# The high weight half in one 512-column matmul, and the bank's two halves added by VectorE

## The chip, the cores and the metric

The kernel runs on one core of a Trainium2 chip. The metric is the device time of one execution in microseconds. In the text TensorE is the engine of the matmuls, VectorE is also called DVE, ScalarE ACT, GpSimd POOL.

## The reference

Three layers are computed on a sequence of 256 tokens with 2048 features, in fp32. The first has a pool mixer, a gated delta rule (six heads), an LRU mixer and a convolutional FFN; the other two have three attention branches each, whose outputs are weighted by gates and summed. What matters here is that nearly all of the work is a matrix product of 256 tokens with fp32 weights:

```python
proj = h @ w_in[l]                                  # first layer, way in
x = x + mixed @ w_out[l]
up = h @ w_up; gate, val = jnp.split(up, 2, axis=-1)
gate = causal_dwconv(gate, conv_w)
x = x + (jax.nn.gelu(gate) * val) @ w_down
u = h @ w_in                                        # each of the two hybrid layers: q, k, v, z, gates
```

In the hybrid layers three branch outputs, each multiplied with its weights, are scaled by a sigmoid of their gate, summed, and multiplied with the output weights.

## The kernel before

All activations lie transposed: 128 features on the partitions, 256 tokens in the free dimension, 16 such tiles for 2048 features. fp32 accuracy comes from a split: weights and activations are each a high half (the value rounded to fp32r) and a low half (the rest). A product is high x high, plus high weight x low activation, plus low weight x high activation. An activation tile is kept as 512 columns, the high half in columns 0 to 255 and the low half behind it.

The weights stream through in *units*. A unit is one block of 128 output features with its 16 tiles of 128 x 128 (2048 columns); branch projections have units of 8 tiles (1024 columns). There are 484 units of 16 tiles and 100 of 8 in this form, and 16 that are cut into several small products (the second stage of the latent projections). SyncE loads a unit into one of four raw buffers (`load_unit`); ScalarE writes the high half `w_hi` (`split_hi`, line 156) in two parts, 3/8 and 5/8 of it, when the unit two before is done; VectorE writes the low half `w_lo = raw - w_hi` (`split_lo`, line 161), part by part; `unit` or `unit_tiles` on TensorE multiplies, three matmuls of 256 columns per tile, into one of two PSUM banks. `unit_done` counts finished units. Units alternate between the two banks and between the two buffers of `w_hi` and `w_lo`.

Every engine works its instructions off in order, and the order is written out by hand: for each unit, VectorE's and ScalarE's code first splits the unit that comes next, then does the work of the stage that this unit belongs to (`hooks`, `side`), then what takes the unit's result out of its bank. The four units of a loop body are b = 0 to 3.

Stages of the first layer: delta rule with the pool mixer's way in (`mix`, in which `filler` puts two tiles of a unit between small dependent matmuls), LRU blocks (`blocks`), W_out (`way_out`), then three times an FFN up half (32 units: gate and value alternate) and a down half (16 units). In the up half, for a gate unit, ScalarE copies the bank with the convolution's last weight (line 641), VectorE adds two shifted terms that it reads from the bank (line 999), ScalarE applies gelu (line 644); for the value unit VectorE multiplies it from the bank (line 1008), ScalarE rounds the product (line 651), VectorE keeps the rest (line 1011).

Stages of each hybrid layer: latent projections (8 units), attention A (`pair_body`), attention B (`head_body`, 8 heads of 4 units, with a rotation that ends at line 1753 before the scores of line 1982), gated sum A, attention C, gated sums B and C (`comb_body`: 16 pairs per branch, a 16-tile unit for the gate, whose sigmoid ScalarE takes from bank 0 in line 1662, and an 8-tile unit that VectorE multiplies from bank 1), and the output projection. In W_out, FFN down and the output projection VectorE adds the bank to `x`.

Of the kernel before, what the change touches and what calls it, by code (L numbers as in the profile page):

```python
# [9 lines left out]
ALU = mybir.AluOpType  # L10
ACT = mybir.ActivationFunctionType
LN_EXP = "natural_log_exp_and_others"

P = 128
# [38 lines left out]
for _name, _n in (("pre", KT), ("cq", 4), ("ckv", 2), ("aq_n", 1), ("aq_r", 1), ("ak_n", 1), ("ak_r", 1),  # L53
# [8 lines left out]
                     "norm_sq", "norm_mm", "tile_sq", "tile_sq2", "tile_mm", "norm_r", "norm_t", "norm_hi", "norm_lo")  # L62
# [46 lines left out]
def build_program(nc, t, out):  # L109

    with ExitStack() as ctx:
# [56 lines left out]
        def unit(pe, n, b, act_of, outs, ready=None):  # L168

            total = sum(g[2] for g in outs)  # L170
            pe.wait_ge(S["lo_done"], 8 * n + 2 * b + 1)
            for o, t0, nt, start, stop in outs:
                for k in range(t0, t0 + nt):
                    if k == first_tiles(total):
                        pe.wait_ge(S["lo_done"], 8 * n + 2 * b + 2)
                    if ready is not None:
                        ready(k)
                    a_hi, a_lo = act_of(k)
                    c = slice(k * P, (k + 1) * P)
                    pe.matmul(o, w_hi[:, b % 2, c], a_hi, start=start and k == t0, stop=False)  # L180
                    pe.matmul(o, w_hi[:, b % 2, c], a_lo, start=False, stop=False)  # L181
                    last = pe.matmul(o, w_lo[:, b % 2, c], a_hi, start=False, stop=stop and k == t0 + nt - 1)  # L182
            last.then_inc(S["unit_done"], 1)

        def unit_tiles(pe, n, b, act_of, o, k0, k1):

            for k in range(k0, k1):
                if k in (0, first_tiles(KT)):
                    pe.wait_ge(S["lo_done"], 8 * n + 2 * b + (1 if k == 0 else 2))
                a_hi, a_lo = act_of(k)  # L190
                c = slice(k * P, (k + 1) * P)
                pe.matmul(o, w_hi[:, b % 2, c], a_hi, start=k == 0, stop=False)
                pe.matmul(o, w_hi[:, b % 2, c], a_lo, start=False, stop=False)
                last = pe.matmul(o, w_lo[:, b % 2, c], a_hi, start=False, stop=k == KT - 1)
            if k1 == KT:
                last.then_inc(S["unit_done"], 1)

        def of(buf, base=0):
            return lambda k: (buf[:, base + k, 0:SEQ], buf[:, base + k, SEQ:2 * SEQ])
# [78 lines left out]
def first_block(nc, t, ctx, S, g):  # L278
    sb, at_least = g["sb"], g["at_least"]
    load_unit, split_hi, split_lo, split_lo_part, unit, unit_tiles, of = (  # L280
        g[k] for k in ("load_unit", "split_hi", "split_lo", "split_lo_part", "unit", "unit_tiles", "of"))
# [6 lines left out]
    with ExitStack() as scope:  # L288
# [84 lines left out]
        def _(pool):  # L373
# [19 lines left out]
            for k in range(4):  # L393
                if k == 3:
                    pool.wait_ge(S["z_copied"], 1)
# [1866 lines left out]
```

## Time and profile before

| | |
|---|---|
| median of 3 runs | 3694.28 us (3692.65 to 3694.87) |
| profiled execution, first to last instruction | 3692.1 us |
| busy: TensorE / VectorE / ScalarE / GpSimd | 96% / 54% / 51% / 4% |
| mean granted clock of TensorE | 0.980 |
| moved by DMA | 584 MB, 158 GB/s in the mean |

The profiled execution shows no time of its own beside its span of 3692.1 us. Busy times of matmuls overlap, so the distance between starts tells the pace, not the duration of one. A granted clock of 1.00 is 2.4 GHz, 0.50 is 1.2 GHz.

In the rows below, a timeline gives start and duration in us, engine, line, operation, output and inputs, and in brackets the idle time before it with its releaser. The table by stage gives from:to and length in us, then busy us (instructions) of TensorE's matmuls, its weight loads, VectorE, ScalarE and GpSimd, the granted clock, DMA's share and GB/s. A group gives its count, then busy us, mean ns of one, and the idle time before with its releasers.

### The profile page before, as it was taken

How to read it: one execution, taken by the hardware profiler on the slowest of the kernel's cores; microseconds unless marked ns; L12 is line 12 of the kernel's file. 1: busy time of each engine (PE TensorE's matmuls, PEld its weight loads, DVE VectorE, ACT ScalarE, POOL GpSimd, SP SyncE). 2: the span in 40 equal slices, each digit the busy share in tenths (PEclk: the TensorE clock that was granted, in tenths of full speed). 3: DMA queues.
4: the chain of work that ended last, by engine and by line, in shares of the span. 5: the costliest groups of instructions: out<-in, count | busy, mean ns of one | idle time of the engine just before them, and what ended most of it. 6: DMA issues, size and time to landing. Idle time of an engine off the chain costs nothing.

```text
span 3692.1 us, 74435 instructions
## 1 busy us (share of the span) xinstructions
PE 3530.3 (96%) x28202; PEld 3442.9 (93%) x28202; DVE 2005.9 (54%) x3133; ACT 1877.3 (51%) x2994; POOL 142.5 (4%) x159
## 2 busy tenths in 40 slices
PE   8999699999999998999999999998999999999999
PEld 7888699999999997899899999998899999999999
DVE  5666445555555545556544555555566644555554
ACT  4444635535534444655545764444565555773443
POOL 0000000000000003000000100000000000110000
PEclk8999899999999998999999999999999999999999
DMA  4223344555555543344345435553434345444554
GB/s 156 103 91 127 109 161 171 182 181 173 182 180 180 182 162 130 121 148 151 130 171 192 173 136 186 188 189 139 140 141 152 135 156 194 171 152 171 184 192 148
DMA packets 89888, 584.03 MB, mean 158 GB/s; under 512 B 10400, under 2 KB 10784, under 8 KB 27552
## 3 DMA queue, kind: packets, MB, share of 16 engines
q1 hardware_dynamic: 88272, 577.54, 44.1%
q0 software_dynamic: 1488, 4.72, 0.4%
q8 instruction: 88, 1.44, 0.2%
q14 instruction: 40, 0.33, 0.0%
HBM read 580.12 MB, written 2.10 MB: 158 GB/s over the span
## 4 chain that ended last, share of the span: by engine, by line
PE 56%; ACT 2%; issue 2%; DVE 1%; DVEq 0%; DMA 0%; ACTq 0%; SPq 0%
PE bank L180 17%; PE bank L182 17%; PE bank L181 17%; PE m L1982 1%; ACT w_hi L156 1%; PE m L1969 1%; PE m L2001 0%; PE m L2010 0%; PE m L234 0%; DVE tn L256 0%; PE m L1984 0%; PE m L2046 0%; PE m L1991 0%; PE m L2012 0%; PE m L2011 0%
## 5 line engine op out<-in xcount | busy, mean ns | idle before, releaser
L161 DVE TENSOR_TENSOR w_lo<-raw,w_hi 128x768 fp32r<-128x768 f32 (+5 forms) x1202 | 1346.4, 1129 | 1047.4 <-ACT w_hi L156 1045.3
L180 PE MATMUL bank<-h,w_hi 128*128 128x256 f32 x5808 | 1677.6, 289 | 45.9 <-DVE h L263 25.4
L181 PE MATMUL bank<-h,w_hi 128*128 128x256 f32 x5808 | 1653.6, 285 | 0.0
L182 PE MATMUL bank<-h,w_lo 128*128 128x256 f32 x5808 | 1653.4, 285 | 0.0
L156 ACT ACTIVATE w_hi<-raw 128x768 fp32r<-128x768 f32 (+5 forms) x1202 | 1107.5, 972 | 167.2 <-PE bank L182 163.7
L180 PEld LDWEIGHTS bank<-h,w_hi 128*128 128x128 f32 x5808 | 1124.8, 194 | 57.3 <-issue 31.6
L181 PEld LDWEIGHTS bank<-h,w_hi 128*128 128x128 f32 x5808 | 1125.9, 194 | 3.0 <-issue 1.4
L182 PEld LDWEIGHTS bank<-h,w_lo 128*128 128x128 f32 x5808 | 1124.7, 194 | 0.0
L180 PE MATMUL bank<-mid,w_hi 128*128 128x256 f32 x1376 | 395.5, 287 | 9.1 <-DVE mid L1930 6.1
L182 PE MATMUL bank<-mid,w_lo 128*128 128x256 f32 x1376 | 386.3, 281 | 0.0
L181 PE MATMUL bank<-mid,w_hi 128*128 128x256 f32 x1376 | 384.9, 280 | 0.0
L180 PE MATMUL bank<-mixed,w_hi 128*128 128x256 f32 x1024 | 298.3, 291 | 22.2 <-DVE mixed L945 16.1
L181 PE MATMUL bank<-mixed,w_hi 128*128 128x256 f32 x1024 | 289.0, 282 | 0.0
L182 PE MATMUL bank<-mixed,w_lo 128*128 128x256 f32 x1024 | 287.4, 281 | 0.0
L180 PEld LDWEIGHTS bank<-mid,w_hi 128*128 128x128 f32 x1376 | 260.1, 189 | 10.8 <-issue 6.5
L181 PEld LDWEIGHTS bank<-mid,w_hi 128*128 128x128 f32 x1376 | 260.3, 189 | 0.9
L182 PEld LDWEIGHTS bank<-mid,w_lo 128*128 128x128 f32 x1376 | 259.5, 189 | 0.0
L1662 ACT ACTIVATE sgy<-bank 128x256 f32<-128x256 f32 x96 | 36.8, 384 | 389.8 <-PE bank L182 389.8
L180 PEld LDWEIGHTS bank<-mixed,w_hi 128*128 128x128 f32 x1024 | 194.9, 190 | 26.9 <-DVE mixed L945 16.5
L181 PEld LDWEIGHTS bank<-mixed,w_hi 128*128 128x128 f32 x1024 | 195.1, 191 | 3.7 <-issue 3.4
L182 PEld LDWEIGHTS bank<-mixed,w_lo 128*128 128x128 f32 x1024 | 195.3, 191 | 0.0
L226 ACT ACTIVATE sqx<-x 128x256 f32 x64 | 26.8, 419 | 239.0 <-DVE x L1951 115.5
(350 smaller groups left out, 3229.7 us busy)
## 6 DMA issues: line engine op xcount, KB each, us to landing
raw<-in_w SPq DMA_DIRECT2D x485, 1024.0 KB, 4.8
raw<-in_w_br SPq DMA_DIRECT2D x96, 512.0 KB, 4.2
raw<-in_w_uq SPq DMA_DIRECT2D x8, 768.0 KB, 4.3
raw<-in_w_ukv SPq DMA_DIRECT2D x8, 512.0 KB, 3.3
bias_t<-in_bias POOLq DMA_DIRECT2D x16, 192.0 KB, 2.9
x<-in_x SPq DMA_DIRECT2D x4, 512.0 KB, 6.5
raw<-in_w_kr SPq DMA_DIRECT2D x4, 512.0 KB, 3.5
out_x<-x SPq DMA_DIRECT2D x1, 2048.0 KB, 6.4
```

The source lines that it names most:

```text
L156: act.activation(w_hi[:, b % 2, c], raw[:, b, c], ACT.Copy).then_inc(S["hi_done"], 1)
L161: dve.tensor_tensor(w_lo[:, b % 2, c], raw[:, b, c], w_hi[:, b % 2, c].bitcast(F32), ALU.subtract).then_inc(S["lo_done"], 1)
L180: pe.matmul(o, w_hi[:, b % 2, c], a_hi, start=start and k == t0, stop=False)
L181: pe.matmul(o, w_hi[:, b % 2, c], a_lo, start=False, stop=False)
L182: last = pe.matmul(o, w_lo[:, b % 2, c], a_hi, start=False, stop=stop and k == t0 + nt - 1)
L226: act.activation(sqx[:, b % 2, 0:SEQ].unsqueeze(1), x[:, k, :], ACT.Square).then_inc(S["tile_sq"], 1)
L1662: act.activation(sg[:, b // 2, :], bank[0][:, 0:SEQ], ACT.Sigmoid).then_inc(S["bank0"], 1)
L1969: pe.matmul(m[0][:, :], sums, sq.rearrange("p k s -> p (k s)"), start=True, stop=True).then_inc(S["h_ss"], 1)
L1982: mm = pe.matmul(m[3 + c][:, a:b], q[:, tok], qk[:, 2, 0:b - a], start=True, stop=br != BR_A)
```

## The change

A tile's high weight half is loaded once and meets the whole 512 columns of the activation tile in one matmul into the whole bank: columns 0 to 255 get high x high, 256 to 511 get high x low. The low weight half meets the high activation half and is added to columns 256 to 511. The result of a unit is then the sum of the two halves of the bank. VectorE forms it with a `tensor_reduce` over a view with the two halves innermost (`gather`) and writes it to SBUF, where everything that read the bank now reads; in W_out, FFN down and the output projection it adds the two halves to `x` one after the other instead (`add_to_x`). The units cut into small products keep the old form (`unit_pieces`).

```diff
+        def wide_tile(pe, o, b, k, act, start, stop):
+            c = slice(k * P, (k + 1) * P)
+            pe.matmul(o[:, :], w_hi[:, b % 2, c], act, start=start, stop=False)
+            return pe.matmul(o[:, SEQ:2 * SEQ], w_lo[:, b % 2, c], act[:, 0:SEQ], start=False, stop=stop)
...
-                    pe.matmul(o, w_hi[:, b % 2, c], a_hi, start=start and k == t0, stop=False)
-                    pe.matmul(o, w_hi[:, b % 2, c], a_lo, start=False, stop=False)
-                    last = pe.matmul(o, w_lo[:, b % 2, c], a_hi, start=False, stop=stop and k == t0 + nt - 1)
...
+        def halves(o):
+            return o[:, :].rearrange("p (v s) -> p s v", v=2)
+
+        def gather(dve, n, b, out):
+            dve.wait_ge(S["unit_done"], 4 * n + b + 1)
+            dve.tensor_reduce(out, halves(bank[b % 2]), AXIS.X, ALU.add).then_inc(S[f"bank{b % 2}"], 1)
+
+        def add_to_x(dve, n, b, ft, T):
+            o = bank[b % 2]
+            dve.wait_ge(S["unit_done"], 4 * n + b + 1)
+            dve.tensor_tensor(x[:, ft, :], x[:, ft, :], o[:, SEQ:2 * SEQ].unsqueeze(1), ALU.add).then_inc(S["x_half"], 1)
+            dve.wait_ge(S["x_half"], T + 1)
+            dve.tensor_tensor(x[:, ft, :], x[:, ft, :], o[:, 0:SEQ].unsqueeze(1), ALU.add).then_inc(S[f"bank{b % 2}"], 1)
```

In the FFN's up half (ScalarE, then VectorE):

```diff
-                        act.wait_ge(S["unit_done"], 4 * n + 2 * s + 1)
+                        act.wait_ge(S["bank0"], 2 * n + s + 1)
                         act.wait_ge(S[f"ff_prod{s}"], third * 8 + i)
-                        act.activation(fg[:, s, :], bank[0][:, 0:SEQ], ACT.Copy,
+                        act.activation(fg[:, s, :], sig[:, s, :], ACT.Copy,
...
                         split_lo(dve, n, 2 * s + 1)
+                        dve.wait_ge(S["fconv"], 2 * pair)
+                        gather(dve, n, 2 * s, sig[:, s, :])
                         dve.wait_ge(S["ftap0"], pair + 1)
...
-                        dve.wait_ge(S["unit_done"], 4 * n + 2 * s + 2)
+                        dve.wait_ge(S[f"ff_prod{s}"], third * 8 + i)
+                        gather(dve, n, 2 * s + 1, sig[:, 2 + s, :])
                         dve.wait_ge(S["ff_gelu"], pair + 1)
                         dve.wait_ge(S[f"ff_hi{s}"], third * 8 + i)
-                        dve.tensor_tensor(fp[:, s, :], fg[:, s, :], bank[1][:, 0:SEQ], ALU.mult).then_inc(S[f"ff_prod{s}"], 1)
+                        dve.wait_ge(S["bank1"], 2 * n + s + 1)
+                        dve.tensor_tensor(fp[:, s, :], fg[:, s, :], sig[:, 2 + s, :], ALU.mult).then_inc(S[f"ff_prod{s}"], 1)
```

In the gated sums (ScalarE, then VectorE):

```diff
-                        act.wait_ge(S["unit_done"], 4 * n + b + 1)
-                        act.wait_ge(S["bank1"], 2 * (n - N_FIRST) + b // 2 - 1)
-                        act.activation(sg[:, b // 2, :], bank[0][:, 0:SEQ], ACT.Sigmoid).then_inc(S["bank0"], 1)
+                        emptied(n, b)
+                        act.activation(sg[:, b // 2, :], sg[:, b // 2, :], ACT.Sigmoid).then_inc(S["gate"], 1)
...
                     if b % 2 == 0:
+                        dve.wait_ge(S["gated"], C - s)
+                        gather(dve, n, b, sg[:, s, :])
                         continue
-                    s = b // 2
-                    dve.wait_ge(S["bank0"], 2 * (n - N_FIRST) + s + 1)
-                    dve.wait_ge(S["unit_done"], 4 * n + b + 1)
+                    gather(dve, n, b, yt[:, s, :])
+                    dve.wait_ge(S["gate"], C + 1)
+                    dve.wait_ge(S["bank1"], 2 * n + s + 1)
```

In the attention branches B and C VectorE gathers each unit after its hooks, waiting first for what ScalarE's copy waited for; ScalarE's copies out of the bank fall away and its squares and exponentials read SBUF:

```diff
                     split_lo(dve, n + (b + 1) // 4, (b + 1) % 4)
                     hooks(b)
+                    if b < 2:
+                        dve.wait_ge(S["qk_n"], 2 * T - 2 if br == BR_B and isinstance(i, int) and i == 0 and b == 0 else 2 * T)
+                    elif b == 2:
+                        dve.wait_ge(S["v_tr"], v_no(l, br, i))
+                    else:
+                        dve.wait_ge(S["z_silu"], T)
+                    gather(dve, n, b, pre[:, (0, 3, 5, 7)[b], :])
```

The delta rule gets one `collect(i, b)` (a gather) per unit at steps 1, 5, 9 and 14 of its head (`head_side`), the pool mixer and the LRU blocks likewise, and their taps read the gathered copy. The banks are counted by two semaphores, `bank0` and `bank1`, throughout.

## Rows read from the trace of the kernel before

**Rows 1.** The page: span, TensorE's busy time, chain that ended last by line.

```profile
span 3692.1 us, 74435 instructions
...
PE 3530.3 (96%) x28202; PEld 3442.9 (93%) x28202; DVE 2005.9 (54%) x3133; ACT 1877.3 (51%) x2994; POOL 142.5 (4%) x159
...
PE bank L180 17%; PE bank L182 17%; PE bank L181 17%; PE m L1982 1%; ACT w_hi L156 1%; PE m L1969 1%; PE m L2001 0%; PE m L2010 0%; PE m L234 0%; DVE tn L256 0%; PE m L1984 0%; PE m L2046 0%; PE m L1991 0%; PE m L2012 0%; PE m L2011 0%
```

**Rows 2.** Busy time by stage: delta rule, FFN up, down, B, C, gated sum.

```profile
71.00:330.00 259.00, 238.59 (x1876) 224.44 (x1875) 162.79 (x325) 117.28 (x238) 22.14 (x26) 1.00 0.28 98
...
834.00:1020.00 186.00, 184.84 (x1539) 184.46 (x1537) 106.38 (x128) 101.42 (x126) 0.00 (x0) 1.00 0.52 180
1020.00:1114.00 94.00, 91.97 (x768) 91.97 (x768) 46.27 (x49) 32.60 (x33) 0.00 (x0) 0.98 0.52 180
...
1583.00:1808.00 225.00, 223.51 (x1749) 213.93 (x1750) 143.28 (x299) 126.98 (x265) 7.14 (x9) 1.00 0.40 145
...
1963.00:2168.00 205.00, 203.66 (x1646) 198.44 (x1645) 105.18 (x162) 144.77 (x223) 20.83 (x21) 1.00 0.47 166
...
2315.00:2453.00 138.00, 138.00 (x1160) 138.00 (x1159) 74.43 (x101) 57.03 (x84) 0.00 (x0) 1.00 0.52 190
```

**Rows 3.** Timeline of TensorE, FFN up: start, duration in us, line, operation.

```profile
1239.72 0.28 PE L182 MATMUL bank<-h,w_lo 128*128 128x256 f32 x1
1239.84 0.28 PE L180 MATMUL bank<-h,w_hi 128*128 128x256 f32 x1
...
1240.20 0.28 PE L180 MATMUL bank<-h,w_hi 128*128 128x256 f32 x1
```

**Rows 4.** Timeline of TensorE where it multiplies 12 columns at full clock.

```profile
43.06 0.25 PE L1149 MATMUL m<-ab_hi,h 128*128 128x12 f32 x1
43.18 0.25 PE L1150 MATMUL m<-ab_lo,h 128*128 128x12 f32 x1
43.29 0.25 PE L1148 MATMUL m<-ab_hi,h 128*128 128x12 f32 x1
```

**Rows 5.** Timeline of TensorE: two merged 512-column passes; the group of that line.

```profile
1641.99 1.02 PE L1969 MATMUL m<-sqx,shared 128*128 128x512 f32 x2
...
L1969 PE MATMUL m<-sqx,shared 128*128 128x512 f32 x96 | 49.3, 594 | 1.9 <-ACT sqx L1516 1.9
```

**Rows 6.** Groups of VectorE by line and form: busy us, mean ns.

```profile
L809 DVE TENSOR_TENSOR tu<-tu,m 128x512 f32<-128x512 f32 x30 | 20.6, 686 | 16.7 <-PE m L1105 16.7
...
L1019 DVE TENSOR_TENSOR x<-x,bank 128x256 f32 x48 | 20.2, 421 | 103.4 <-PE bank L182 103.4
...
L939 DVE TENSOR_TENSOR_SCAN rs<-sig,pre 128x256 f32<-128x256 f32 x6 | 3.8, 678 | 4.1 <-POOL pre L409 4.1
```

**Rows 7.** Timeline of ScalarE and VectorE over two units, FFN up.

```profile
1248.09 0.47 ACT L641 ACTIVATE xg<-bank,v 128x256 f32<-128x256 f32 x1 [2.88 <-PE bank L182]
...
1253.72 0.42 DVE L1008 TENSOR_TENSOR xg<-xg,bank 128x256 f32<-128x256 f32 x1
...
1254.28 0.42 ACT L651 ACTIVATE mixed<-xg 128x256 f32 x1 [2.10 <-DVE xg L1008]
...
1256.73 1.49 DVE L161 TENSOR_TENSOR w_lo<-raw,w_hi 128x1280 fp32r<-128x1280 f32 x1 [0.17 <-ACT w_hi L156]
```

**Rows 8.** Timeline of TensorE, ScalarE and VectorE around one gate unit.

```profile
2252.26 0.28 PE L182 MATMUL bank<-h,w_lo 128*128 128x256 f32 x1
...
2252.67 0.38 ACT L1662 ACTIVATE sgy<-bank 128x256 f32<-128x256 f32 x1 [4.69 <-PE bank L182]
...
2253.82 0.96 DVE L161 TENSOR_TENSOR w_lo<-raw,w_hi 128x768 fp32r<-128x768 f32 x1 [3.83 <-ACT w_hi L156]
...
2255.21 0.28 PE L180 MATMUL bank<-h,w_hi 128*128 128x256 f32 x1
```

**Rows 9.** Timeline in attention B: end of the rotation, start of the scores.

```profile
1655.50 0.43 DVE L1753 TENSOR_TENSOR qk<-tn,sqx 128x256 f32<-128x256 f32 x1
...
1656.43 1.48 PE L1982 MATMUL m<-qk 128*128 128x128 f32 x8
```

More of the change, by code:

```diff
@@ L166, in split_lo, with unit @@
                 split_lo_part(dve, n, b, k, cols)
[L168 to L182 removed]
+        def wide_tile(pe, o, b, k, act, start, stop):
+            c = slice(k * P, (k + 1) * P)
+            pe.matmul(o[:, :], w_hi[:, b % 2, c], act, start=start, stop=False)
+            return pe.matmul(o[:, SEQ:2 * SEQ], w_lo[:, b % 2, c], act[:, 0:SEQ], start=False, stop=stop)
+        def unit(pe, n, b, act_of, o, tiles=KT, start=True, stop=True, ready=None):
+            pe.wait_ge(S["lo_done"], 8 * n + 2 * b + 1)
+            for k in range(tiles):
+                if k == first_tiles(tiles):
+                    pe.wait_ge(S["lo_done"], 8 * n + 2 * b + 2)
+                if ready is not None:
+                    ready(k)
+                last = wide_tile(pe, o, b, k, act_of(k), start and k == 0, stop and k == tiles - 1)
             last.then_inc(S["unit_done"], 1)
@@ L1136, in mix @@
                 fill(2)
-            unit(pe, 0, 0, of(h), [(bank[0][:, 0:SEQ], 0, KT, True, True)], normed(pe, 0))
-            fill = filler(0, free, 1)
+            unit(pe, 0, 0, of(h), bank[0], ready=normed(pe, 0))
+            fill = filler(0, 1)
             fill(8)
@@ L1918, in _ @@
                     split_lo(dve, n0 + (b + 1) // 4, (b + 1) % 4, {5: HALF, 6: HALF}.get(b, UNIT))
+                    if b < 6:
+                        gather(dve, n0 + b // 4, b % 4, y[:, b, :])
+                dve.wait_ge(S["unit_done"], 4 * n0 + 8)
+                dve.tensor_reduce(y[:, 6, :], halves(bank[0]), AXIS.X, ALU.add).then_inc(S["bank0"], 1)
+                dve.memset(stat[:, 3, 3:4], 0.0).then_inc(S["bank1"], 1)
                 def latents(k):
@@ L2093, in comb_body @@
                     if b % 2 == 0:
[L2094 removed]
+                        unit(pe, n, b, of(h), bank[0])
                         continue
@@ L2142, in way_out @@
                         free(n, b)
-                        unit(pe, n, b, split_parts, [(bank[b % 2][:, 0:SEQ], 0, KT, True, True)], y_split if first and b == 0 else None)
+                        unit(pe, n, b, split_parts, bank[b % 2], ready=y_split if first and b == 0 else None)
                         if not (first and b == 0):
```

271 lines of the change are left out of this document (126 added, 145 removed).

## The prediction, written before the changed kernel was run

> **What bounds the kernel now.** I read the page first: TensorE is busy 96% of the span, and lines 180 to 182, the three matmuls of a tile, hold 51% of the chain that ended last [rows 1]. Then the stages: in the FFN and in the gated sums TensorE has no gap at all (138.00 of 138.00 us), in the attention hardly one, and in the delta-rule stage it is busy 239 of 259 us, with waits between [rows 2]. So a cheaper tile is worth something nearly everywhere, but only as far as the next chain allows. Then the matmuls one by one: they follow each other every 120 ns (three in 0.36 us) [rows 3]. What that 120 ns is decides the first half of this forecast. Last, the order of VectorE (DVE) and ScalarE (ACT) around one unit, which decides the second half: DVE is busy 106 of 186 us in the FFN's up half and 74 of 138 us in the gated sums [rows 2], so it has room on average, but it works in order.
>
> **The tile.** Before: three weight loads and three matmuls of 256 columns, 0.360 us. After: two loads, one matmul of 512 and one of 256 columns; the columns are the same 768. A matmul of only 12 columns with such a load follows its neighbour after 0.11 us [rows 4], so the load of 128 columns alone takes about 0.11 us, and the 0.12 us is that load beside a stream, with some 10 ns more than the load. A longer matmul hides its successor's load completely. The nearest row for its price is the pair of 512-column fp32 matmuls (two passes per column): 1.02 us for both and 0.59 for one, so 0.43 us from start to start; half of it, one pass, is 0.215 [rows 5]. The 256-column matmul keeps 120 ns, since the next load still has to fit under it. I take 0.216 + 0.120 = 0.336 us per tile, 24 ns less than 0.360. Bounds: 0.327 if the short one falls to the load's 111 ns; 0.360 if a column costs 120/256 = 0.47 ns whatever the length. Of 12-column and 512-column rows, the second is nearer to the new shape, and it shows no surplus per column. A unit of 16 tiles falls from 5.76 to 5.38 us, one of 8 from 2.88 to 2.69. In many stretches the spacing averages a little under 119 ns (1160 matmuls in 138 us) [rows 2], so I count 0.33 us per 16-tile unit on average. All 8544 wide tiles (484 x 16 + 100 x 8) at 20 ns would be 174 us.
>
> The Trainium skill (TensorE: Matmul & The Clock Gate, Back-to-back issue gap) gives N/2.4 + 2.5 ns for an isolated matmul. That is 216 ns for 512 columns, as I take it, but 109 for 256, where the rows show 120; by the page alone a tile would go from 328 to 325 ns, a gain of 21 us on 8544 tiles before any new cost. The measured 120 decides for me. No run here shows yet whether the surplus goes away.
>
> **The gather.** The trace has no reduction over a full bank. DVE passes over 512 fp32 elements from PSUM take 0.686 us, over 256 0.421; the slowest kind, the scan, takes 0.678 for 256, thus about 1.2 for 512 as an estimate; from 420 plus half the difference to 686 I get 0.55 as the lower bound (512 read, 256 written) [rows 6]. I take 0.69. Each gather precedes the work that ScalarE did directly from the bank, so a hand-over DVE to ACT is added: 0.14 us (product ends 1254.14, L651 starts 1254.28 [rows 7]). The additions to x get a second 0.42 us and a semaphore between. ACT loses copies (0.38 each), nearly all where it had room. Waits that move to DVE (for the gate's silu, the norms, the transposed v) were already met in ACT; behind them on DVE stand the low-half subtractions, on which TensorE waits.
>
> **Stage by stage.**
> FFN up, 96 units. Here DVE and ACT form one serial loop over two units, because DVE's queue puts each split before the next gather and ACT's next split comes after gelu or the product's copy. Even unit: from ACT's copy (1248.09) through taps, gelu, split to the product (1253.72) 5.63 us. Odd unit: product to the end of the second low half (1256.73 + 1.49) 4.50 us [rows 7]. Together 10.1 us, hidden today under two units, 11.52. The change adds 0.69 + 0.14 to the even part and 0.69 + 0.15 (the product waits for its own gather) to the odd part: 11.8 us, over the 10.8 that TensorE would need. TensorE's gain is lost and 0.28 us per pair is added: 48 x 0.28 = +13 us.
> Gated sums, 96 pairs of a 16-tile and an 8-tile unit. The next long unit's weights need: last matmul of the long unit (2252.26), sigmoid 2252.67, split, low half from 2253.82 to 2254.78, 2.52 us; the next long unit starts at 2255.21, 0.43 later [rows 8]. New: 0.69 + 0.14 + 0.03 (sigmoid from SBUF) more, 3.38 us, against 8 tiles in 2.7. Period 3.42 + 15 x 0.336 + 0.216 = 8.68 us, before 24 x 0.3575 = 8.58: 96 x 0.1 = +10 us.
> Attention B, 16 heads: DVE's rotation ends at 1655.93 and the scores that need it start at 1656.43 [rows 9], already close. The gather puts 0.6 us before it (gather and hand-over, less ACT's copy). I estimate that TensorE waits about 0.4 us there and again at the probabilities, of the 1.3 us that four units would give; 16 x -0.45 = -7 us instead of -21.
> Attention C, 64 units, no rotation, DVE 105 of 205 us: TensorE stays the bound, -20 us. Output projections and W_out, 48 units: the sum into x gets 0.57 us longer but the split behind it ends some 3 us before it is needed, -15. FFN down, 48 units, same, -14. Latent projections -4. Attention A (two wide units of four, DVE chains) -1.
> Delta rule and pool, 28 units in 259 us: each head has four gathers; two fall under filler matmuls, two lie in the chain (in the fourth level and in the state recurrence), about +1.5 us, against 64 tiles x 20 ns of which half is exposed: +5 us for all. LRU: two gathers before the split that TensorE waits for, less the tiles: +1.
> Sum: 13 + 10 - 7 - 20 - 15 - 14 - 4 - 1 + 5 + 1 = -32. The profiled execution lasts 3692.1 us in its span, 2.2 us under the median of the runs, 3694.3; the sum goes on that median: 3662 us.
> DMA stays hidden: 190 GB/s and a share of 0.52 in the densest stage, which has no gap [rows 2].
>
> **Rivals.**
> *Columns set the price* (0.360 us per tile stays). For it: load and stream are equally long, so the trace can't separate surplus per matmul from surplus per column. Against it: [rows 4, 5]. Then every DVE term stands alone: FFN up +13, gated sums 3.42 + 15 x 0.3575 + 0.24 = 9.02 against 8.58, 96 x 0.44 = +42, B +8, delta rule and LRU +12, A +3, nothing gained elsewhere: 3694 + 78 = 3772 us, slower. The page's formula (skill, as above) is this case in a milder form.
> *The reduction runs at the scan's pace*, 1.2 us. For it: a result every second element is unusual work; against it: the 512 pass from PSUM at one element per cycle. Each FFN pair costs 1.04 us more (+50), each gated pair 0.5 (+50), B, delta rule, LRU some +30: 3662 + 130 = about 3790, slower. Each 0.1 us of a gather costs 10 us in the FFN, 10 in the gated sums and about 6 elsewhere, so the gain of 32 is used up from about 0.82 us upward.
> *Nothing of DVE shows* (ACT and DVE overlap better than I read): the full 174 us, 3520.
> *A wait elsewhere*, most likely in the delta rule or attention A, where chains alternate engines: up to +70 us, in the middle +35, 3697.
> The Trainium skill (VectorE: DVE Perf Modes, the perf-mode tier table) lists tensor_reduce with the 1x mode alone; that speaks for 0.69 and against less.
>
> **Numbers.** Forecast 0.68, columns 0.09, slow reduction 0.09, wait elsewhere 0.10, all of the gain 0.04. Inside the forecast, a short reduction (0.55) takes 13 + 13 us from FFN and gated sums, and a tile of 0.327 takes 24 us from the units that TensorE bounds and 13 from the gated sums: low end 3600. Its own range is 3610 to 3700. The high end, 3750, takes in the case of a wait elsewhere and a third of the two slow cases (a reduction up to 1.0 us, a price per column only half as bad); what is left out above is 0.12 and below 0.04. A difference under 0.2% (7 us) can't be told from none. Of the forecast 0.60 is faster, 0.07 the same and 0.01 slower; of the wait elsewhere 0.02, 0.04 and 0.04; with the other three: faster 0.66, same 0.11, slower 0.23.
>
> **What would show it.** Starts of the 512-column matmul and its successor 0.216 and 0.120 apart (tile); the reduction at 0.69 us; FFN up at 5.9 us per unit, TensorE idle before a unit's first matmul and released by the low half; gated sums with a gap of some 0.6 us before each long unit; C, down and output stages shorter by 5 to 6%. Wrong if a 512-column matmul takes 240 ns, if the reduction takes over 0.82 us, or if the loop of the FFN is not serial.

## The result, and the profile after

The changed kernel takes **3750.2 us** (median of 4 runs, 3747.1 to 3754.9); the kernel before, on the same chip in the same series, 3694.6 (3692.7 to 3696.0). The ratio is 1.0156, 95% interval 1.0144 to 1.0169: **55.6 us slower**, where I forecast 3662 us, 32 faster.

The page of the profile after, its span, busy times and largest groups [rows 1]:

```profile
span 3746.7 us, 58074 instructions
...
PE 3505.3 (94%) x19658; PEld 2984.2 (80%) x19658; DVE 2361.0 (63%) x3717; ACT 1835.4 (49%) x2818; POOL 135.7 (4%) x159
...
L172 PE MATMUL bank<-h,w_hi 128*128 128x512 f32 x6240 | 2276.3, 407 | 91.2 <-DVE w_lo L162 61.9
...
L219 DVE TENSOR_REDUCE sgy<-bank 128x256 f32<-128x512 f32 x192 | 131.9, 687 | 135.0 <-PE bank L173 135.0
```

TensorE issues 8544 fewer matmuls and its busy time falls by only 25 us; VectorE gains 355 us; and TensorE's idle time grows, above all ahead of the first matmul of a unit: its waits for the low half of the weights (w_lo) sum to 62.4 us, before to 14.0. The reduction lasts 687 ns, as forecast (0.69). Windows by stage, columns as in [rows 2] (delta rule, FFN up thirds 1 and 2, attention C, a gated sum):

```profile
70.00:297.00 227.00, 202.41 (x1249) 170.31 (x1248) 151.33 (x299) 102.71 (x200) 19.82 (x24) 0.98 0.26 93
861.00:1056.00 195.00, 183.56 (x1019) 155.14 (x1018) 123.62 (x158) 100.83 (x126) 0.00 (x0) 1.00 0.47 170
1152.00:1335.00 183.00, 181.46 (x1021) 155.56 (x1020) 123.83 (x158) 81.85 (x111) 0.00 (x0) 1.00 0.51 182
...
2003.00:2207.00 204.00, 198.05 (x1134) 169.81 (x1135) 127.67 (x194) 137.05 (x192) 16.56 (x21) 1.00 0.45 167
2354.00:2497.00 143.00, 138.89 (x772) 117.56 (x770) 95.82 (x133) 56.67 (x85) 0.00 (x0) 1.00 0.49 183
```

The gated sum had no gap before and has 4 us of gaps now; third 1 of the FFN's up half, whose matmuls are those of third 2, is 12 us longer than it.

Stage times, from the end of one stage's last unit to the end of the next one's, as changes in us against before in the profiled executions (experiments below; their names are short for what they change). The column of the forecast is the prediction's own sum; "delta rule and pool" counts from the end of the fourth unit:

```
stages                      forecast   after   gathers  wide   three    wide
                                               alone    alone  orders   into x
FFN up, 3 thirds              +13      +22.7   +23.8    -13.5  -22.3    +1.4
gated sums, 6                 +10      +18.8   +34.7    -24.4  -31.6    -2.8
delta rule and pool            +5      +12.4   +12.8     -0.2   +4.0    -0.1
LRU                            +1       +0.6    +1.6     -0.7   -1.0    +0.1
attention B, 2                 -7       -3.0    +3.8    -10.9   -2.8     0.0
attention C, 2                -20       -1.7    +7.8    -10.1   -2.9     0.0
W_out, output projections     -15       -0.7    +4.8     -5.0   -4.4    -4.1
FFN down, 3                   -14       +6.0    +8.4     -5.4   -3.6    -5.6
latent, attention A            -5       -0.8    +3.9     -2.9   -0.8    +1.1
sum                           -32      +54.3  +101.6    -73.1  -65.4   -10.0
```

The sum of after, +54.3, is the difference of the spans (3746.7 - 3692.1 = 54.6). Changes of up to 3 us in a row also appear where nothing was changed (the gated sums are at +21.7 in the run of experiment 5, which touches the FFN alone), so small entries say little.

### The profile page after: what moved, and what is told of

Same layout as the page of the kernel before. It is cut to its first block and busy times, and to the rows that moved or that the text cites. A ratio compares the mean times of both kernels' runs of the same rounds, so it can differ in the third digit from the quotient of the medians.

```text
span 3746.7 us, 58074 instructions
## 1 busy us (share of the span) xinstructions
PE 3505.3 (94%) x19658; PEld 2984.2 (80%) x19658; DVE 2361.0 (63%) x3717; ACT 1835.4 (49%) x2818; POOL 135.7 (4%) x159
## 5 line engine op out<-in xcount | busy, mean ns | idle before, releaser
L172 PE MATMUL bank<-h,w_hi 128*128 128x512 f32 x6240 | 2276.3, 407 | 91.2 <-DVE w_lo L162 61.9
L173 PE MATMUL bank<-h,w_lo 128*128 128x256 f32 x6240 | 1753.5, 281 | 0.0
L172 PEld LDWEIGHTS bank<-h,w_hi 128*128 128x128 f32 x6240 | 1183.7, 190 | 414.4 <-DVE w_lo L162 93.0
L157 ACT ACTIVATE w_hi<-raw 128x768 fp32r<-128x768 f32 (+5 forms) x1202 | 1098.8, 968 | 193.1 <-PE bank L173 186.3
L173 PEld LDWEIGHTS bank<-h,w_lo 128*128 128x128 f32 x6240 | 1189.2, 191 | 4.6 <-issue 2.9
L172 PE MATMUL bank<-mid,w_hi 128*128 128x512 f32 x1280 | 458.6, 397 | 5.9 <-DVE mid L1963 5.4
L172 PE MATMUL bank<-mixed,w_hi 128*128 128x512 f32 x1024 | 373.2, 405 | 28.1 <-DVE mixed L976 15.4
L172 PEld LDWEIGHTS bank<-mid,w_hi 128*128 128x128 f32 x1280 | 241.1, 188 | 59.2 <-DVE mid L1963 6.0
L1671 ACT ACTIVATE sgy<-sgy 128x256 f32<-128x256 f32 x96 | 40.3, 419 | 453.1 <-DVE sgy L219 453.0
L172 PEld LDWEIGHTS bank<-mixed,w_hi 128*128 128x128 f32 x1024 | 196.2, 192 | 74.3 <-issue 17.0
L219 DVE TENSOR_REDUCE sgy<-bank 128x256 f32<-128x512 f32 x192 | 131.9, 687 | 135.0 <-PE bank L173 135.0
L219 DVE TENSOR_REDUCE pre<-bank 128x256 f32<-128x512 f32 x150 | 103.3, 688 | 66.7 <-PE bank L173 66.5
```

The costliest lines, as they stand in the source:

```text
L157: act.activation(w_hi[:, b % 2, c], raw[:, b, c], ACT.Copy).then_inc(S["hi_done"], 1)
L172: pe.matmul(o[:, :], w_hi[:, b % 2, c], act, start=start, stop=False)
L173: return pe.matmul(o[:, SEQ:2 * SEQ], w_lo[:, b % 2, c], act[:, 0:SEQ], start=False, stop=stop)
L219: dve.tensor_reduce(out, halves(bank[b % 2]), AXIS.X, ALU.add).then_inc(S[f"bank{b % 2}"], 1)
L1671: act.activation(sg[:, b // 2, :], sg[:, b // 2, :], ACT.Sigmoid).then_inc(S["gate"], 1)
```

## The experiments

**1. Each half of the change alone.** Gathers alone: all reductions and their waits, but the old tile of three matmuls, into the two halves of the bank.

```diff
-pe.matmul(o[:, :], w_hi[:, b % 2, c], act, start=start, stop=False)
+pe.matmul(o[:, 0:SEQ], w_hi[:, b % 2, c], act[:, 0:SEQ], start=start, stop=False)
+pe.matmul(o[:, SEQ:2 * SEQ], w_hi[:, b % 2, c], act[:, SEQ:2 * SEQ], start=False, stop=False)
```

> The changed kernel with the old tile: three 256-column matmuls, high x high into the first half of the bank, the two others into the second half; every gather and every second addition to x stays. It computes the same. Theory 1 (the gathers alone are the loss, and the wide matmul gives some of it back wherever TensorE is the bound): slower than the changed kernel's 3750, about 3790 us, with attention C, FFN down and the output projections 2 to 4% longer than in the changed kernel. Theory 2 (nearly all stages now run at the pace of VectorE and ScalarE, so that the tile's price no longer matters): 3750 to 3760 us.

Measured: 3797.2 us, ratio 1.0284 (1.0267 to 1.0301), +104.6 us. Wide alone: the kernel before with the wide tile, the bank's left half read directly as before; the product of the high weights and the low activations is computed, but left out of the sum.

```diff
-pe.matmul(o, w_hi[:, b % 2, c], a_hi, start=start and k == t0, stop=False)
-pe.matmul(o, w_hi[:, b % 2, c], a_lo, start=False, stop=False)
+pe.matmul(full[:, :], w_hi[:, b % 2, c], both[0], start=start and k == t0, stop=False)
```

> The kernel before with the wide matmul and without the gathers: the high weight half meets all 512 columns in one matmul, the low half goes to columns 0 to 255, and everything reads columns 0 to 255 as before, so that high weight x low activation is left out of the result. Theory 1 (a tile costs 0.347 instead of about 0.358 us in TensorE-bound stages): 8544 tiles x 11 ns = 94 us at most, some of it hidden by chains: 3610 to 3630 us. Theory 2 (the wide matmul gives nothing, what the changed kernel's tiles seem to save is an effect of their irregular starts): 3690 us.

Measured: 3620.7 us, ratio 0.9805 (0.9789 to 0.9822), -72 us. So the tile is worth 72 us and not 174, and the gathers cost 105. Together they would give +33; both at once gave +56. Most of the missing 23 us stand in two rows of the table: in the FFN's up half the two columns add to +10.3 and after has +22.7, in the gated sums to +10.3 and +18.8. There most of the tile's gain isn't collected, since VectorE and ScalarE set the pace.

**2. The gather's length.** The kernel after, with each gather a copy of the bank's left half in place of the reduction over both; the right half is left out. Waits and hand-overs stay.

```diff
-dve.tensor_reduce(out, halves(bank[b % 2]), AXIS.X, ALU.add)
+dve.tensor_copy(out, bank[b % 2][:, 0:SEQ])
```

> The changed kernel with each gather replaced by a copy of columns 0 to 255 alone (the second half of the bank is left out of the result; the additions to x stay whole). Waits, order and hand-overs are the same, the VectorE instruction falls from 0.69 to about 0.42 us. Theory 1 (the duration of the reduction is what the serial loops feel): 0.54 us per pair of units in the FFN up halves where TensorE waits for the loop, 0.27 per pair in the gated sums, some in the delta rule: 3700 us, give or take 15. Theory 2 (the hand-over and the order of VectorE's queue are the cost, not the length): 3735 us or more.

Measured: 3681.2 us, ratio 0.9971 (0.9959 to 0.9982), 69 us less than after, somewhat more than the 35 to 65 that I expected. FFN up goes from +22.7 to +0.9 and the gated sums from +18.8 to -9.0. The latter, 27.8 us over 96 pairs, is 0.29 us per pair, about the 0.27 by which a pass of 0.42 us [rows 6] is shorter than 0.69, as it would be with one gather per pair fully in that chain. The delta rule's twenty units behind the fourth, without the pool mixer's, keep +8.1 of their +10.7: there the length is not most of the cost.

**3. What a matmul of a given width costs.** A kernel of its own that computes nothing of the reference: rows of matmuls, each with its own load of 128 columns, nothing between them.

> Matmuls alone, none of the reference's work (the output is the input x): runs of matmuls with a fresh fp32r weight load each, of 64, 128, 192, 256, 320, 384 and 512 columns in one bank, then 256 and 512 with alternating banks, then 512 and 256 in turn, in the same bank and in two. Theory 1 (a surplus of some 14 ns per matmul that carries a load): 0.111 us up to 192 columns, then 0.120, 0.147, 0.174, 0.228. Theory 2 (a price per column of 0.47 ns): 0.120, 0.150, 0.180, 0.240. Theory 3 (a matmul that accumulates into the columns its predecessor wrote has to wait for it): alternating banks bring 256 columns to about 0.110 and 512 to 0.216, and the turn of 512 and 256 is cheaper in two banks than in one.

The timeline of TensorE, where equal matmuls of one line are merged (start, duration, count); the lines are 256 columns (L61), 384 (L65), 512 (L67), 256 in two banks in turn (L69), 512 in two banks (L71), then 512 and 256 in turn (L73, L74):

```profile
57.61 11.69 PE L61 MATMUL bank<-h,w 128*128 128x256 f32 x96
69.13 7.21 PE L63 MATMUL bank<-h,w 128*128 128x320 f32 x48
...
76.18 8.48 PE L65 MATMUL bank<-h,w 128*128 128x384 f32 x48
84.50 21.96 PE L67 MATMUL bank<-h,w 128*128 128x512 f32 x96
106.30 11.68 PE L69 MATMUL bank<-h,w 128*128 128x256 f32 x96
117.81 11.07 PE L71 MATMUL bank<-h,w 128*128 128x512 f32 x48
128.72 0.39 PE L73 MATMUL bank<-h,w 128*128 128x512 f32 x1
128.95 0.28 PE L74 MATMUL bank<-h,w 128*128 128x256 f32 x1
129.06 0.40 PE L73 MATMUL bank<-h,w 128*128 128x512 f32 x1
```

From start to start: 256 columns (69.13 - 57.61) / 96 = 120.0 ns, 384 columns (84.50 - 76.18) / 48 = 173.3, 512 columns (106.30 - 84.50) / 96 = 227.1. The slope is (227.1 - 120.0) / 256 = 0.418 ns per column, one column per cycle of 2.4 GHz; what is left is 13 ns per matmul, at 512 columns as at 256. Two banks in turn change nothing (119.9 and 227.3). 512 and 256 in turn take 236 + 117 = 353 ns. In the kernel after, gaps left out, a tile takes 347 to 351 ns on the mean of most stages, 353 in the latent projections; TensorE's timeline in the FFN, three starts of one tile and the next (0.34 us), and the start of the following unit:

```profile
1250.88 0.39 PE L172 MATMUL bank<-h,w_hi 128*128 128x512 f32 x1
1251.11 0.27 PE L173 MATMUL bank<-h,w_lo 128*128 128x256 f32 x1
1251.22 0.40 PE L172 MATMUL bank<-h,w_hi 128*128 128x512 f32 x1
...
1254.81 0.50 PE L172 MATMUL bank<-h,w_hi 128*128 128x512 f32 x1 [0.30 <-DVE w_lo L162]
```

So neither of the prediction's two prices holds: neither 0.216 us with no surplus, nor 0.47 ns per column. A matmul with its load costs its columns and 13 ns; the wide tile has two such surpluses where the old one had three, and saves 13 ns at best.

Even these 13 ns are not there everywhere. In the kernel before, gaps left out, an old tile takes 360 ns on the mean of the FFN's up thirds, but 350 to 353 in its down halves, in W_out and in the output projections. TensorE before, in a down half, two starts one tile apart (0.35 us; 0.36 in [rows 3]):

```profile
1060.29 0.28 PE L182 MATMUL bank<-mixed,w_lo 128*128 128x256 f32 x1
...
1060.64 0.28 PE L182 MATMUL bank<-mixed,w_lo 128*128 128x256 f32 x1
```

There the wide tile, at 347, saves 3 to 6 ns. Why the old tile is shorter there was not tried; nor why the wide one takes 353 ns in this test and in some stages, and 347 in others.

The Trainium skill (TensorE: Matmul & The Clock Gate, Back-to-back issue gap) gives N/2.4 + 2.5 ns for an isolated matmul and 131 ns per matmul at 512 columns as a sustained pace. The rows disagree with both: 120 and 227 ns for 256 and 512 columns.

**4. The place of a gather in the delta rule.** Between two heads TensorE waits for k_t, 1.40 us a head before and 2.74 after. The timelines after, ScalarE, VectorE and TensorE:

```profile
164.32 0.42 ACT L543 ACTIVATE mixed<-oy 128x256 f32 x1 [1.64 <-POOL oy L419]
166.06 0.42 ACT L468 ACTIVATE sig<-pre 128x256 f32<-128x256 f32 x1 [1.32 <-DVE pre L219]
166.44 0.69 ACT L515 ACTIVATE rs<-m,eps 128x512 f32<-128x512 f32 x1
...
165.00 0.43 DVE L864 TENSOR_TENSOR mixed<-oy,mixed 128x256 f32 x1 [3.22 <-ACT mixed L543]
165.34 0.68 DVE L219 TENSOR_REDUCE pre<-bank 128x256 f32<-128x512 f32 x1
...
168.83 0.41 PE L1063 MATMUL m<-shared,k_t 128*128 128x128 f32 x2 [2.74 <-DVE k_t L803]
```

VectorE waits 3.22 us for ScalarE's copy of mixed, although the gate's unit is long done, and reads the gate's bank only then; ScalarE's exponential of the gate waits for it, and behind that in ScalarE's queue stands the logarithm (L515) on which k_t depends. From the copy to the logarithm it is 2.12 us. Before, ScalarE read the bank itself, and it was 0.85.

```diff
 elif k == 13:
     one_plus(i, 2)
+    collect(i, 3)
 elif k == 14:
-    collect(i, 3)
     one_plus(i, 3)
```

> The kernel after, with one thing moved: in the delta rule VectorE reads the gate's bank (the fourth gather of a head) before it waits for the low half of the mixed output, not behind it. Theory (place in the queue): after the change, TensorE waits 2.74 us per head for k_t, before it 1.40, because the gather of z and its hand-over stand between the copy of mixed and the Ln of the norm on ScalarE (0.85 us from copy to Ln before, 2.12 after). With the gather in VectorE's idle 3.2 us the wait for k_t falls to 1.3 us or less, the stage from 226.9 to about 218.5 us, the kernel from 3750 to 3742. Rival (VectorE's work itself): the gathers cost the time wherever they stand, so the stage stays within 2 us of 226.9 and the kernel at 3748 to 3751.

The same rows with the gather early:

```profile
163.00 0.42 ACT L543 ACTIVATE mixed<-oy 128x256 f32 x1 [1.64 <-POOL oy L419]
163.33 0.40 ACT L468 ACTIVATE sig<-pre 128x256 f32<-128x256 f32 x1
163.63 0.67 ACT L515 ACTIVATE rs<-m,eps 128x512 f32<-128x512 f32 x1
...
160.38 0.68 DVE L219 TENSOR_REDUCE pre<-bank 128x256 f32<-128x512 f32 x1
```

The gather sits in VectorE's idle time, the logarithm starts 0.63 us after the copy, the longest wait for k_t is 1.2 us, and the twenty units named in experiment 2 go from 226.9 to 220.0 us (216.2 before the change). The granted clock adds little: after, it is 0.96 in three of the four heads of this stretch and 1.00 in the fourth, which takes 45.3 us against 45.5 to 45.7; with the gather early a head takes 43.8, before 43.5, both at 1.00. The kernel took 3747.1 us, ratio 1.0147 (1.0130 to 1.0164): 7 us of a stage are shown, in the whole they are no more than the measurement can tell. Some +3.8 us of the stretch stay; the two gathers inside its chain were not tried apart.

**5. The table loads of the FFN.** ScalarE's timeline after, third 0 of the up half:

```profile
942.34 1.28 ACT L653 ACT_TABLE_LOAD   x1
943.64 0.42 ACT L653 ACTIVATE xg<-xg 128x256 f32<-128x256 f32 x1
...
960.81 1.28 ACT L157 ACT_TABLE_LOAD   x1 [0.17 <-issue]
962.10 2.01 ACT L157 ACTIVATE w_hi<-raw 128x768 fp32r<-128x768 f32 x2
```

One lies ahead of a gelu, while VectorE still makes the taps; the other ahead of a split on which the next unit waits. They occur in the bodies of thirds 0 and 1 only, and they were there before too, with TensorE busy 184.84 of 186 us in third 1 [rows 2].

> The kernel after, with gelu in the FFN left out (a copy in its place), so that ScalarE loads no function table in the FFN's loop. Theory (table loads lengthen the serial loop): thirds 0 and 1 of the FFN's up half take 210.6 and 196.2 us, third 2, whose body has no table load, 183.9. Without the loads of 1.28 us each, two per body of two pairs, third 1 comes down to about 184 and third 0 by as much, 24 us together: 3726. Third 2 stays within 1 us. Rival (the loads lie in time in which ScalarE waits anyway, and thirds 0 and 1 are long for another reason, such as the transfers or the start of a third): thirds 0 and 1 change by under 5 us together, 3745 to 3751.

Measured: 3737.9 us, ratio 1.0118 (1.0101 to 1.0135). Thirds 0 and 1 fall by 10.6 and 8.9 us, third 2 by nothing (+0.1). That is one exposed load per body of two pairs, 8 x 1.28 = 10.2 us; without gelu's load the gelu starts 1.82 us after ScalarE's tap, with it 1.83, so that one was hidden. The forecast of 24 us counted both. The whole falls by less than the two thirds together, 12 us, since other stages came out longer in this run by some 9 us in all, the gated sums by 3; nothing was changed in them.

The Trainium skill (ScalarE: Activation LUTs, What ACT_TABLE_LOAD costs) gives 1283 ns for the load and 1380 for a drain with it, 2.66 us per switch. The trace agrees with the first; the next instruction starts 1.30 us after the load's start, and a second 1.38 us doesn't show behind it.

**6. The order of ScalarE's work in the FFN.** After, a timeline of ScalarE and VectorE over two units of third 2, where no table is loaded [rows 7]:

```profile
1250.77 0.51 ACT L650 ACTIVATE xg<-sig,v 128x256 f32<-128x256 f32 x1 [2.37 <-DVE sig L219]
1252.61 0.42 ACT L653 ACTIVATE xg<-xg 128x256 f32<-128x256 f32 x1 [1.32 <-DVE xg L1035]
1252.93 2.00 ACT L157 ACTIVATE w_hi<-raw 128x768 fp32r<-128x768 f32 x2
1257.64 0.42 ACT L660 ACTIVATE mixed<-xg 128x256 f32 x1 [2.72 <-DVE xg L1046]
...
1249.85 0.68 DVE L219 TENSOR_REDUCE sig<-bank 128x256 f32<-128x512 f32 x1
...
1256.37 0.68 DVE L219 TENSOR_REDUCE sig<-bank 128x256 f32<-128x512 f32 x1
1257.09 0.43 DVE L1046 TENSOR_TENSOR xg<-xg,sig 128x256 f32<-128x256 f32 x1
...
1261.41 0.68 DVE L219 TENSOR_REDUCE sig<-bank 128x256 f32<-128x512 f32 x1
```

From gather to gather of the even units it is 11.56 us: gather, tap, two taps of VectorE, gelu, split, low half, gather, product, and so on, each waiting for the one ahead. It is the serial loop that the prediction put at 11.8. But the split of the next weights (L157) needs nothing of gelu (L653): it stands behind it in the queue alone.

```diff
+if s == 0:
+    split_hi(act, n, 2)
+else:
+    split_hi(act, n + 1, 0)
 act.wait_ge(S["fconv"], 2 * pair + 2)
 act.activation(fg[:, s, :], fg[:, s, :], ACT.Gelu_apprx_tanh).then_inc(S["ff_gelu"], 1)
-if s == 0:
-    split_hi(act, n, 2)
-else:
-    split_hi(act, n + 1, 0)
```

> The kernel after, with ScalarE's order changed in the FFN's up half alone: the split of the next unit's weights (its high half) stands before gelu, not behind it. Gathers, tile and all else stay. Theory (a serial loop of two engines, not the amount of work): from the even unit's gather to the next even unit's low half VectorE and ScalarE no longer pass each other gelu and taps, the loop falls from 11.5 to 12.3 us per pair below TensorE's 11.2, thirds of 210.6, 196.2, 183.9 us become about 193, 182, 179: 3714. Rival (work, not order: VectorE's five passes and two gathers, or ScalarE with its table loads, fill the time): third 2 falls by at most 2 us, thirds 0 and 1 by at most 5, 3740 to 3750. Slower is possible if the product then waits for a later gelu.

Measured: 3703.4 us, ratio 1.0030 (1.0019 to 1.0041). The thirds fall by 16.7, 18.7 and 6.4 us, to 193.9, 177.5 and 177.5; every unit of thirds 1 and 2 takes 5.55 us, 16 x 346.9 ns, with or without table loads. The windows of those two thirds show TensorE without a gap, and VectorE about as busy as after (123.6 and 123.8 us):

```profile
844.00:1021.00 177.00, 177.00 (x1022) 155.90 (x1021) 123.86 (x159) 100.86 (x126) 0.00 (x0) 1.00 0.53 188
1113.00:1290.00 177.00, 177.00 (x1023) 156.04 (x1022) 125.98 (x159) 80.95 (x111) 0.00 (x0) 1.00 0.53 189
```

The down halves fall too, by 9.5 us together: their first unit waits for the up half's last product, and the product comes sooner.

**7. The order in the gated sums.** VectorE's and ScalarE's timelines after, around the end of a long unit:

```profile
2405.26 0.69 DVE L219 TENSOR_REDUCE sgy<-bank 128x256 f32<-128x512 f32 x1 [1.38 <-PE bank L173]
2407.18 0.96 DVE L162 TENSOR_TENSOR w_lo<-raw,w_hi 128x768 fp32r<-128x768 f32 x1 [1.22 <-ACT w_hi L157]
...
2405.99 0.42 ACT L1671 ACTIVATE sgy<-sgy 128x256 f32<-128x256 f32 x1 [5.42 <-DVE sgy L219]
2406.32 1.99 ACT L157 ACTIVATE w_hi<-raw 128x768 fp32r<-128x768 f32 x2
```

The sigmoid (L1671) waits for the gather, and the split of the next long unit's weights stands behind the sigmoid.

```diff
 split_hi(act, n + (b + 1) // 4, (b + 1) % 4, (HALF, UNIT)[b % 2])
+if b % 2 == 1:
+    emptied(n, b - 1)
+    act.activation(sg[:, b // 2, :], sg[:, b // 2, :], ACT.Sigmoid).then_inc(S["gate"], 1)
 hooks(b)
-if b % 2 == 0:
-    emptied(n, b)
-    act.activation(sg[:, b // 2, :], sg[:, b // 2, :], ACT.Sigmoid).then_inc(S["gate"], 1)
```

> The kernel after, with ScalarE's order changed in the gated sums alone: the sigmoid of a pair stands behind the split of the next long unit's weights, not before it. The bank is already free by the gather, so TensorE waits for no sigmoid. Theory (gather, hand-over, sigmoid, split and low half are one chain between two long units): a pair of units takes 8.8 us after against 8.59 before; with the chain 0.69 + 0.14 + 0.4 us shorter TensorE has no gap left and a pair takes 24 tiles x 0.349 = 8.4 us: 96 pairs x 0.45 = 43 us less, 3707. Rival (VectorE's queue: split, gather, gather, product and sum already fill the pair, or the product now waits for the late sigmoid): a gap of at least 0.3 us stays, 3730 to 3755.

Measured: 3695.9 us, ratio 1.0006 (0.9997 to 1.0016). The six stages fall by 49.7 us together. With the new order gather and split start at the same moment, and the low half 0.88 us after the gather's start instead of 1.92; a pair takes 8.33 us, 24 tiles of 347 ns:

```profile
2390.88 2.01 ACT L157 ACTIVATE w_hi<-raw 128x768 fp32r<-128x768 f32 x2 [4.40 <-PE bank L173]
2392.80 0.40 ACT L1670 ACTIVATE sgy<-sgy 128x256 f32<-128x256 f32 x1
...
2390.88 0.69 DVE L219 TENSOR_REDUCE sgy<-bank 128x256 f32<-128x512 f32 x1 [1.95 <-PE bank L173]
2391.76 0.96 DVE L162 TENSOR_TENSOR w_lo<-raw,w_hi 128x768 fp32r<-128x768 f32 x1 [0.19 <-ACT w_hi L157]
```

**8. The three moves together, and their controls.** All three in the kernel after:

> The kernel after with the three moves together: the gate's bank read early in the delta rule, the next split before gelu in the FFN, the sigmoid behind the next split in the gated sums. Theory (three separate chains): alone they gave 3.1, 46.8 and 54.3 us; together 3750 - 104 = 3646, at 3635 to 3655, under the kernel before by about 47 us, since TensorE then bounds nearly every stage and the wide tile's 10 ns count. Rival (the moves share a cover, or TensorE's granted clock falls when the gaps close): 3660 to 3695, with a granted clock below 0.97 in the stages that lost their gaps.

Measured: **3631.4 us, ratio 0.9844 (0.9828 to 0.9861)**: 60 us under the kernel before and 115 to 119 under the change as it was made (by the ratios, and by the medians of two series), with every gather in it; it lies below my 3635 to 3655. Page and windows (FFN up third 1, a gated sum); the granted clock is 1.00 in both windows, so closing the gaps cost no clock:

```profile
span 3627.2 us, 58074 instructions
...
L172 PE MATMUL bank<-h,w_hi 128*128 128x512 f32 x6240 | 2244.4, 402 | 48.3 <-DVE h L291 25.2
...
828.00:1005.00 177.00, 177.00 (x1023) 156.18 (x1022) 124.09 (x159) 101.11 (x126) 0.00 (x0) 1.00 0.53 189
...
2273.00:2405.00 132.00, 132.00 (x762) 116.47 (x761) 94.58 (x133) 56.72 (x83) 0.00 (x0) 1.00 0.55 198
```

The same with the old tile of three matmuls (the diff of experiment 1):

> The same three moves and all gathers, but the tile is the old one of three 256-column matmuls, into the two halves of the bank. Theory: with the chains hidden the tile is worth its measured 10 ns nearly everywhere, the 72 us that the wide tile alone gave against before: 3646 + 70 = 3715 (3705 to 3725), 20 us over before, and these 20 us are what the gathers still cost (delta rule, first units after the FFN's up half). Rival (the gathers still bind a stage, so the tile shows less there): below 3700.

Measured: 3706.6 us, ratio 1.0046 (1.0029 to 1.0063). The wide tile is worth 75 us here, its full price; without it the gathers and orders lie 15 us over before.

The kernel before with the two moves that apply to it (FFN and gated sums):

> The kernel before, with the two moves that apply to it: the next split before gelu in the FFN, the sigmoid behind the next split in the gated sums. Its banks are read directly, with no gather. Theory: TensorE had no gap there, so nothing is won: 3688 to 3698. The sigmoid now frees the long unit's bank 2.4 us after its end, which a unit of 8 tiles (2.85 us) still covers, if narrowly. Rival one (the moves are gains of their own, whatever the tile): 3600 to 3670. Rival two (the bank comes free too late): the gated sums get 0.2 us per pair or more, 3710 and up.

Measured: 3684.5 us, ratio 0.9982 (0.9973 to 0.9992). The two moves gain about 7 us without the change, where I had expected nothing: 9 in the gated sums of the profiled execution, none in the FFN. With it they gain 101 in the two runs that made them one by one: nearly all of that mends what the gathers lengthened. Against this kernel the gathers cost 22 us with the old tile (3706.6 - 3684.5), where they cost 105 without the moves. Stage by stage the rest lies in attention C (6.6), the delta rule (4.7), attention B (3.8), the LRU (3.5), the latent projections with attention A (3.3) and the stages that add to x (3.3), and was not taken apart.

The kernel before with the wide tile only in the units that are added to x, by two additions of 0.42 us each:

```diff
-dve.tensor_tensor(x[:, ft, :], x[:, ft, :], bank[b % 2][:, 0:SEQ].unsqueeze(1), ALU.add)
+dve.tensor_tensor(x[:, ft, :], x[:, ft, :], bank[b % 2][:, SEQ:2 * SEQ].unsqueeze(1), ALU.add).then_inc(S["x_half"], 1)
+dve.wait_ge(S["x_half"], T + 1)
+dve.tensor_tensor(x[:, ft, :], x[:, ft, :], bank[b % 2][:, 0:SEQ].unsqueeze(1), ALU.add)
```

> The kernel before, with the wide tile only where a unit is added to x (the output matrix of the first block, the FFN's down half, the output projections: 96 units), two additions of a half bank each in place of one. No gather anywhere. Theory: the stages fall as with the wide tile alone, by 2.3, 0.8, 3.2, 1.4, 1.4 and 1.3 us, 10 in all, less up to 3 for longer additions: 3683 to 3688. Rival (the second addition delays the next split): within 3 us of before or above.

Measured: 3687.6 us, ratio 0.9990 (0.9980 to 0.9999). The stages concerned fall by 9.7 us against 10.4 with the wide tile alone: the second addition seems hidden, though the difference is within what unchanged rows move by. In the whole, 3.7 us, it is at the edge of what can be told.

A gather as one addition of the two halves, both read from the bank, was not tried.

## Why the prediction was wrong

The forecast was -32 us and the result +55.6. The distance is some 88 us. In the forecast's own terms it stands in the down halves (20 us), attention C (18), W_out and the output projections (14), the FFN's up half (10), the gated sums (9), the delta rule (7) and 8 more in attention B and the latent projections with attention A. Two terms failed in most of these rows: the tile's price, and the cost of gathers and second additions, put at nothing in the stages that I took for bound by TensorE.

- **The tile, the largest error.** "A longer matmul hides its successor's load completely. ... I take 0.216 + 0.120 = 0.336". It was 0.347 to 0.351 in the kernel: 236 and 117 ns alone, a surplus of 13 ns over the columns at any length from 256 up. I read the surplus as a collision of load and stream of equal length, and priced 512 columns from half the start-to-start distance of two fp32 matmuls that I read as two passes each [rows 5], where no such surplus shows. Why it is missing there wasn't tried. Measured alone the tile was worth 72 us, 8.5 ns for each of 8544 tiles, where I counted 20: in attention C -10 and not -20, in W_out and the output projections -5 and not -15, in the down half -5 and not -14. In the last two groups I had also priced the old tile too high: it took 350 to 353 ns there, not 360.
- **Stages with nothing to pay.** For attention C, W_out, the output projections and the down halves the forecast had a gain and no cost. The gathers and second additions alone cost 7.8, 4.8 and 8.4 us there, 21 in all. In the down halves, and perhaps in the output projections, part of it is the first unit, which waits for the last product of the stage ahead: with the orders of experiments 6 and 7 the down halves and the output projections came to -3.6 and -4.4, near the tile's own -5.4 and -5.0.
- **The gather's length was right**, 0.687 us for 0.69, and so was the mechanism in the stages where it binds: a serial loop in the FFN and a chain between long units in the gated sums. Third 2, the FFN's up half as I modelled it, ran at 11.5 to 11.6 us per pair against 11.8 forecast. The gated pair was forecast at 8.68 with a tile of 0.336; the same formula with 0.349 gives 3.42 + 15 x 0.349 + 0.236 = 8.89, and 8.8 to 8.9 was measured for the usual pair (8.59 before). That is again the tile's error, 16 x 0.013 us per pair. The row shows +18.8 and not the 28 us that 0.29 per pair would give; the last sum of each layer has its full +5.4, while sums A and B, which hold a few long pairs of up to 17 us, lie at +2 each. Why was not taken apart. The 3.42 in the formula is the 3.38 of the chain and 0.04 more that I did not derive.
- **FFN up: a table load overlooked.** In thirds 0 and 1 the loop carries a load of 1.28 us per two pairs, 8 per third, which was covered before and not after: some 20 of the 22.7 us (experiment 5). I had modelled the loop on a stretch without it. Without the loads the row was +3.4 and not the +13 of the forecast, since the loop took 11.5 to 11.6 us per pair and not 11.8: two errors that partly cancel, so that +13 lay as near as it did by luck.
- **The delta rule, +12.4 for +5.** I looked for the gathers in the chain of levels and states. More than half of the cost (7 of the 10.7 us of experiment 2's stretch) was elsewhere, in the fourth gather, which waits in VectorE's queue behind an operation it has nothing to do with (experiment 4).
- **FFN down, +6.0 for -14.** Besides the tile, I left out the cost of the gathers and additions (+8.4 alone) and that a down half begins with the last product of the up half, and so with a gather and its hand-over; the order of experiment 6 took 9.5 us off these stages.
- **Attention C, -1.7 for -20.** I took it for bound by TensorE, with nothing to pay; after, TensorE is busy 198 of 204 us. The tile alone gave -10.1 and the gathers alone cost +7.8. Where these stand wasn't taken apart.
- Attention B (-3.0 for -7) came out near its term by luck: the tile alone gave -10.9 where I counted -21, and the gathers alone cost 3.8 where I counted 14. LRU (+0.6 for +1) is too small to judge.
- Not everything called free of gaps was: rows 2 show TensorE busy 184.84 of 186 us in the up half and 91.97 of 94 in the down half.

Of the rivals, the price per column was wrong as a mechanism, though its time, 3772, lay nearer than mine; the slow reduction was wrong; of the wait elsewhere the place was half right (the delta rule).

## What to carry to other kernels

When a step is added between a matmul's result and its reader, its cost is not its length times its count. It depends on what stands behind it in the in-order queues: in the gated sums a gather shorter by 0.27 us gave 0.29 per pair, in other stages little. Here the gathers cost 105 us, and 22 (3706.6 against 3684.5) once a split stood ahead of a gelu, another ahead of a sigmoid, and a gather ahead of a wait, none of which it depended on. Ahead of such a change, follow the loop over the engines in each variant of the stage, with its table loads, its first unit and its last, and ask of every instruction in it whether the next one needs it. And measure a new instruction shape by itself before counting it 8544 times.

## What the hardware showed that was not expected

- A row of single-pass matmuls with a load of 128 columns each starts every 120, 147, 173 and 227 ns for 256, 320, 384 and 512 columns at the full granted clock: one column per cycle and 13 ns more, whether one bank is written or two in turn. Matmuls of 64 and 192 columns start every 110 to 112 ns at that clock, about the spacing at 12 columns [rows 4], so the load sets it. Those of 128 columns all ran at a granted clock of 0.50, every 213 ns.
- When 512 and 256 columns alternate, the long one takes 236 ns and the short one 117, 6 ns more than the sum of each alone. In the kernel the same tile took 347 ns in some stages and 353 in others.
- A switch of ScalarE's tables cost 1.1 to 1.3 us where it was exposed (10.6 and 8.9 us for eight each), about the 1.28 us of the load itself.
- A reduction of a bank's two halves, 512 elements read from PSUM and 256 written, took 0.687 us, as long as a pass over 512 elements (0.686 [rows 6]).
